# A fused decoder layer: the last down product in column halves, gates dealt anew between the last attention rows, and a mean copied out of its bank

### Which function is being tuned?

```python
def reference(x, ffn1_w_up, ffn1_w_down, ln1_g, ln1_b, w_in, b_gate, conv_w, conv_b,
              w_proj_attn, w_proj_conv, w_out, ln2_g, ln2_b, ffn2_w_up, ffn2_w_down,
              ln3_g, ln3_b):
    for l in range(DEPTH):
        x = layer_norm(ALPHA * x + 0.5 * swiglu(x, ffn1_w_up[l], ffn1_w_down[l]), ln1_g[l], ln1_b[l])
        mix = hybrid_mixer(x, w_in[l], b_gate[l], conv_w[l], conv_b[l],
                           w_proj_attn[l], w_proj_conv[l], w_out[l])
        x = layer_norm(ALPHA * x + mix, ln2_g[l], ln2_b[l])
        x = layer_norm(ALPHA * x + 0.5 * swiglu(x, ffn2_w_up[l], ffn2_w_down[l]), ln3_g[l], ln3_b[l])
    return x
```

### What was edited?

The last down product (tile 3) is computed in two halves of 256 columns, with the two halves overlapping: five outputs of the first half, then three pairs of one output of the second and one of the first, then the last five of the second. The weights that both halves use are kept, eight panels of them in the buffer of the attention values, the others in the ring. The first half's norm is placed between the products of the second, and GpSimd multiplies its rows with the root; the sums of the second half take the last row straight into the accumulation on TensorE instead of adding it on VectorE. The stores of tile 3 are then 16 of 256 columns, and those of tile 2 wait until the last weight panel has landed.

At the end of tile 3's attention, all eight attention gates are computed before and between the last rows' drains (four before), in the buffers of the convolution as well, and the first two projections run side by side with their last block last (not shown in the diff below, which is cut to its core). In the other tiles one gate stands behind each of the four last pieces. In the last norm of tiles 0 and 1, ScalarE copies the mean out of its PSUM bank, and the bank is free with the copy.

```diff
@@ -178,6 +184,11 @@
 
+def mean_kept(t, li):
+
+    return t < 2 and li == 2
+
+
 def rows_of(t):
...
@@ -366,9 +377,14 @@
         out += [("X", t)] + rows + [("X", None)]
-        gp = [(k, t, c, u) for (k, c, u) in GP_ORDER] if t < 3 else gp_side(0, 4)
-        tail = last[0] + gp[0:1] + last[1] + last[2] + gp[1:3] + last[3] + gp[3:4]
-        gp = gp[4:]
+        gp = [(k, t, c, u) for (k, c, u) in GP_ORDER] if t < 3 else gp_side(0, 8)
+        if t < 3:
+            tail = []
+            for x in last:
+                tail += x + [gp.pop(0)]
+        else:
+            tail = gp[0:3] + last[0] + gp[3:4] + last[1] + gp[4:6] + last[2] + gp[6:7] + last[3] + gp[7:8]
+            gp = gp[8:]
         if t < 3:
...
@@ -377,13 +393,27 @@
     out += with_norm(held, 3, 1, 2, 0, False) + [("E",) + u for u in held]
-    units = stage_ffn(3, 2)
+    units = stage_ffn(3, 2)[:2 * NJ]
     last = []
     for i, x in enumerate(units):
         last += [x] + ([("LF", 3, 1, (i - 3) // 2)] if 3 <= i < 19 and i % 2 else []) + ([("PL",)] if i == 2 * NJ - 1 else [])
     out += with_norm(last, 2, 2, 32, 2)
-    out += [("LM", 3, 2), ("LR", 3, 2)] + [(k, 3, 2, c) for c in range(8) for k in ("LX", "LF")]
-    return out
+    def final(n, half):
+        return [("F", n, part, half) for part in range(2)]
+
+    for n in range(LEAD):
+        out += final(n, 0)
+    for n in range(LEAD, 8):
+        out += final(n - LEAD, 1) + final(n, 0)
+    rest = [x for n in range(8 - LEAD, 8) for x in final(n, 1)]
+    for i, x in enumerate(rest):
+        if i == 2:
+            out.append(("FM", 0))
+        if 3 <= i:
+            out += [("FX", 0, c) for c in range(8) if c + 3 == i]
+        out.append(x)
+    out += [("FX", 0, c) for c in range(len(rest) - 3, 8)]
+    return out + [("FM", 1)] + [("FX", 1, c) for c in range(8)]
 
...
@@ -638,10 +690,39 @@
 
+            def final_down(n, part, half):
+                unit = ("F", n, part, half)
+                if part == 0:
+                    b, before = any_bank(unit, ("resid", "F", n, half))
+                    open_bank(before)
+                else:
+                    b = bank_of[unit] = bank_of["F", n, 0, half]
+
+                def first(k):
+                    if (n, half) == (0, 0) and part == 1 and k >= 8:
+                        e.wait_ge(*at("hid", 3, 2, 11 + k))
+                if (n, half) == (0, 0):
+                    e.wait_ge(*at("hid", 3, 2, 10 + 8 * part))
+                group(unit, b, lambda k: hF[:, 11 * part + k, cols(half)], first, part == 0, part == 1, TH)
+
+            def final_sums(half):
+                rest = [(late[:, cols(half)], ("acc", "F", half, 6 + (half == 0), 0)),
+                        (late[:, T:2 * T][:, cols(half)], ("acc", "F", half, 6 + (half == 0), 1))]
+                own = [(xfc(3, 2, 7)[:, cols(half)], ("resid", "F", 7, half)), (sq(7)[:, cols(half)], ("sq", "F", half, 7))]
+                for m in range(2):
+                    b, before = any_bank(("FM", half, m), ("xc", "F", half, 7) if m == 0 else ("lnd", "F", half))
+                    open_bank(before)
+                    e.wait_ge(*at(*rest[m][1]))
+                    ins = e.matmul(pbk[b][:, 0:TH], lhsT=onesf[:], rhs=rest[m][0], start=True, stop=(half == 0), skip_group_check=(half == 1))
+                    if half == 1:
+                        e.wait_ge(*at(*own[m][1]))
+                        ins = e.matmul(pbk[b][:, 0:TH], lhsT=onesf[:], rhs=own[m][0], start=False, stop=True, skip_group_check=True)
+                    ins.then_inc(*sig("mm", "FM", half, m))
+
             def norm_sums(t, li):
                 a1, a2 = accs(t, li)
                 for m, a in enumerate((a1, a2)):
-                    b, before = any_bank(("LM", t, li, m), (("xc", t, li, 7) if bare(t, li) else ("lnd", t, li, "nmr")) if m == 0 else ("lnd", t, li, "var"))
+                    b, before = any_bank(("LM", t, li, m), (("xc", t, li, 7) if bare(t, li) else ("mcp", t, li) if mean_kept(t, li) else ("lnd", t, li, "nmr")) if m == 0 else ("lnd", t, li, "var"))
                     open_bank(before)
...
@@ -868,10 +969,38 @@
 
+            def final_square(n, half):
+                e.wait_ge(*at("resid", "F", n, half))
+                wait_free(("tb", 2 + n % 2))
+                wait_free(("tb", 2 + n % 2, half))
+                if (n, half) != (7, 1):
+                    free["tb", 2 + n % 2, half] = ("acc", "F", half, max(1, n), 1)
+                e.activation(out=sq(n)[:, cols(half)], in_=xfc(3, 2, n)[:, cols(half)], func=AF.Square).then_inc(*sig("sq", "F", half, n))
+
+            def final_scale(half):
+                a1, a2 = late[:, cols(half)], late[:, T:2 * T][:, cols(half)]
+                e.wait_ge(*at("mm", "FM", half, 0))
+                e.activation(out=a1, in_=pbk[bank_of["FM", half, 0]][:, 0:TH], func=AF.Square).then_inc(*sig("msq", "F", half))
+                e.wait_ge(*at("lnd", "F", half))
+                e.activation(out=a2, in_=a2, func=AF.Ln, bias=epst[:, 0:1], scale=1.0).then_inc(*sig("rstd", "F", half, 0))
+                e.wait_ge(*at("rstd", "F", half, 0))
+                e.activation(out=a2, in_=a2, func=AF.Exp, scale=-0.5).then_inc(*sig("rstd", "F", half, 1))
+
+            def final_rows(half, c):
+                g0, b0 = V_LN[2]
+                x = xfc(3, 2, c)[:, cols(half)]
+                e.wait_ge(*at("xhp" if half == 0 else "xhat", "F", half, c))
+                e.activation(out=x, in_=x, func=AF.Identity, bias=vec[:, b0 + c:b0 + c + 1],
+                             scale=vec[:, g0 + c:g0 + c + 1]).then_inc(*sig("xfn", "F", half, c))
+
             def norm_scale(t, li):
                 a1, a2 = accs(t, li)
                 e.wait_ge(*at("mm", "LM", t, li, 0))
                 e.activation(out=a1, in_=pbk[bank_of["LM", t, li, 0]][:, :], func=AF.Square).then_inc(*sig("msq", t, li))
+                if mean_kept(t, li):
+                    wait_free(("tb", 2))
+                    free["tb", 2] = ("lnd", t, li, "nmr")
+                    e.copy(out=tb[2][:], in_=pbk[bank_of["LM", t, li, 0]][:, :]).then_inc(*sig("mcp", t, li))
                 e.wait_ge(*at("lnd", t, li, "var"))
...
@@ -960,8 +1089,11 @@
                 wait_free(("tb", i))
+                if i > 3:
+                    for name, *after in (("co", 3, 7), ("tap", 3, 7, 0), ("halo_out", 3, 7)):
+                        e.wait_ge(*at(name, *after))
                 free["tb", i] = ("gy", t, c, 1) if t == 3 and u == 1 else ("mrg", t, c)
-                e.activation(out=tb[i][:], in_=pbk[bank_of["GA", t, c, u]][:, :], func=AF.Tanh,
+                e.activation(out=gates[i][:, 0:T], in_=pbk[bank_of["GA", t, c, u]][:, :], func=AF.Tanh,
                              bias=hb[:, 8 * u + c:8 * u + c + 1], scale=0.5).then_inc(*sig("sga", t, c, u))
...
@@ -1066,6 +1204,60 @@
 
+            def final_add_square(half, n):
+                a2 = late[:, T:2 * T][:, cols(half)]
+                e.wait_ge(*at("sq", "F", half, n))
+                if n == 1:
+                    e.tensor_tensor(out=a2, in0=sq(0)[:, cols(half)], in1=sq(1)[:, cols(half)], op=ALU.add).then_inc(*sig("acc", "F", half, 1, 1))
+                else:
+                    e.wait_ge(*at("acc", "F", half, n - 1, 1))
+                    e.tensor_tensor(out=a2, in0=a2, in1=sq(n)[:, cols(half)], op=ALU.add).then_inc(*sig("acc", "F", half, n, 1))
+
+            def final_resid(n, half):
+                a1 = late[:, cols(half)]
+                x = xfc(3, 2, n)[:, cols(half)]
+                e.wait_ge(*at("mm", "F", n, 1, half))
+                e.wait_ge(*at("xfn", 3, 1, n))
+                e.scalar_tensor_tensor(out=x, in0=pbk[bank_of["F", n, 1, half]][:, 0:TH], scalar=0.5 * C_FFN if tanh_form(3, 2, NJ - 1) else C_FFN,
+                                       in1=x, op0=ALU.mult, op1=ALU.add).then_inc(*sig("resid", "F", n, half))
+                if (n, half) != (7, 1) and n > 0:
+                    e.wait_ge(*at("resid", "F", n, half))
+                    if n == 1:
+                        e.tensor_tensor(out=a1, in0=xfc(3, 2, 0)[:, cols(half)], in1=x, op=ALU.add).then_inc(*sig("acc", "F", half, 1, 0))
+                    else:
+                        e.wait_ge(*at("acc", "F", half, n - 1, 0))
+                        e.tensor_tensor(out=a1, in0=a1, in1=x, op=ALU.add).then_inc(*sig("acc", "F", half, n, 0))
+                if n > 1:
+                    final_add_square(half, n - 1)
+                if (n, half) == (7, 0):
+                    final_add_square(half, 7)
+
+            def final_centre(half, c):
+                x = xfc(3, 2, c)[:, cols(half)]
+                e.tensor_tensor(out=x, in0=x, in1=pbk[bank_of["FM", half, 0]][:, 0:TH], op=ALU.subtract).then_inc(*sig("xc", "F", half, c))
+
+            def final_stats(half):
+                a1, a2 = late[:, cols(half)], late[:, T:2 * T][:, cols(half)]
+                e.wait_ge(*at("msq", "F", half))
+                if half == 1:
```

(136 more changed lines are left out.)

2 lines of the change are left out of this document (added).

### Where does the old version spend its time?

One profiled execution on the slowest core, in us unless ns is written; L12 is line 12 of the kernel. 1 busy time (PEld: TensorE's weight loads), 2 busy tenths in 40 slices (PEclk: granted clock), 3 DMA queues, 4 the chain that ended last, 5 costly groups with the idle time before them and its releaser, 6 DMA issues.

```text
span 1817.5 us, 30864 instructions; the slowest of 8 cores (1810.9 to 1817.5 us)
## 1 busy us (share of the span) xinstructions
PE 1750.3 (96%) x9712; PEld 877.7 (48%) x9712; DVE 1057.2 (58%) x1977; ACT 734.4 (40%) x1574; POOL 238.6 (13%) x456
## 2 busy tenths in 40 slices
PE   6999999999999999999999998999999999999996
PEld 2444544444644444444555544554455555554442
DVE  1135456557555676555667676765567777547345
ACT  1114333354432333253544444445355665543332
POOL 2111111111111111111111101111111110011110
PEclk9999999999999999999999999999999999999998
DMA  9999998899779899999777966988995555379993
GB/s 163 172 170 150 203 167 139 158 199 166 130 136 151 132 170 188 156 199 171 130 131 130 149 117 122 179 140 175 185 152 94 106 105 94 70 131 189 156 176 91
DMA packets 85596, 270.08 MB, mean 149 GB/s; under 512 B 9408, under 2 KB 12480, under 8 KB 85440
## 3 DMA queue, kind: packets, MB, share of 16 engines
q0 software_dynamic: 67056, 234.45, 77.8%
q1 hardware_dynamic: 18384, 33.64, 5.9%
HBM read 485.70 MB, written 16.78 MB: 276 GB/s over the span
## 4 chain that ended last, share of the span: by engine, by line
PE 88%; DVE 4%; DMA 3%; issue 2%; ACT 2%; DVEq 0%; POOL 0%; ACTq 0%; POOLq 0%; SPq 0%
PE pb L595 38%; PE scr L595 35%; PE pb L726 3%; DMA ring<-wpk 2%; PE scr L708 2%; PE scr L674 2%; PE pb L753 2%; PE pb L748 1%; PE pb L674 1%; PE scr L647 1%; DMA KT<-spill 1%; PE scr L710 1%; DVE bm L1166 1%; PE scr L800 0%; DVE tb L1017 0%
## 5 line engine op out<-in xcount | busy, mean ns | idle before, releaser
L595 PE MATMUL pb<-xb,ring 128*128 128x512 bf16 x2512 | 583.3, 380 | 5.7 <-DVE acc L1092 2.5
L595 PE MATMUL scr<-xb,ring 128*128 128x512 bf16 x2144 | 494.4, 382 | 23.8 <-POOL kmT L1325 13.9
L1311 POOL DMA_DIRECT2D ring<-wpk x440 | 232.8, 530 | 1522.6 <-PE scr L595 561.3
L595 PEld LDWEIGHTS pb<-xb,ring 128*128 128x128 bf16 x2512 | 238.7, 98 | 272.6 <-issue 10.0
L595 PEld LDWEIGHTS scr<-xb,ring 128*128 128x128 bf16 x2144 | 208.1, 98 | 269.9 <-issue 35.7
L595 PE MATMUL pb<-hF,ring 128*128 128x512 bf16 x796 | 179.8, 379 | 0.0
L595 PE MATMUL scr<-hF,ring 128*128 128x512 bf16 x756 | 169.5, 379 | 0.0
L869 ACT ACTIVATE tb<-xf 128x512 f32<-128x512 f32 x80 | 50.5, 632 | 235.6 <-DVE xf L1055 202.7
L595 PEld LDWEIGHTS pb<-hF,ring 128*128 128x128 bf16 x796 | 76.3, 98 | 85.6
L916 ACT ACTIVATE P<-scr,bias 128x256 bf16<-128x256 f32 (+1 forms) x240 | 89.7, 483 | 58.1 <-DVE bias L1188 52.2
L595 PEld LDWEIGHTS scr<-hF,ring 128*128 128x128 bf16 x756 | 72.7, 98 | 83.2 <-issue 0.6
(11 more groups left out here) (154 smaller groups left out, 1863.9 us busy)
## 6 DMA issues: line engine op xcount, KB each, us to landing
ring<-wpk POOLq DMA_DIRECT2D x440, 512.0 KB, 9.2
spill<-xf SPq DMA_DIRECT2D x32, 256.0 KB, 10.8
xf<-xT SPq DMA_DIRECT2D x3, 2048.0 KB, 26.8
hF<-spill SPq DMA_DIRECT2D x24, 256.0 KB, 9.7
outT<-xf SPq DMA_DIRECT2D x24, 256.0 KB, 9.8
xb<-xT POOLq DMA_DIRECT2D x3, 1024.0 KB, 13.8
xf<-xT SPq DMA_DIRECT2D x8, 256.0 KB, 7.9
KT<-spill SPq DMA_DIRECT2D x8, 256.0 KB, 9.4
```

The costliest lines, as they stand in the source:

```text
L595: ins = e.matmul(pbk[b][:, :], lhsT=w[:, c0:c0 + 128], rhs=rhs(i), start=(opens and i == 0), stop=(closes and i == last), skip_group_check ...
L1311: e.dma_start(out=ring[slot][:], in_=src).then_inc(*landed("slot%d" % slot, gi))
```

### How fast was the old version?

| | |
|---|---|
| median of 3 runs | 1818.66 us (1816.07 to 1822.3) |
| the profiled execution's own time | 1819.05 us |
| its span (slowest core; cores 1810.9 to 1817.5 us) | 1817.5 us |
| TensorE matmul busy | 1750.3 us, 96% |
| VectorE busy | 1057.2 us, 58% |
| ScalarE busy | 734.4 us, 40% |
| GpSimd busy | 238.6 us, 13% |
| share of TensorE in the chain that ended last | 88% |
| share of VectorE, DMA, ScalarE in that chain | 4%, 3%, 2% |

### What was expected?

The prediction took TensorE, busy 96% of the span, to bound the kernel. Gains of 4.9 (mean), 4.5 and 1 (gates) and net 6 us (tail) sum to 16.4 us, 1802 us; with an allowance 1803 us, range 1797 to 1811.

### Did it help?

The edit hardly moved the run time (-0.37%).

The changed kernel takes 1812.41 us (median of 7 runs, 1810.55 us the lowest), the kernel before 1818.66 us. The ratio is 0.9963 with a 95% interval of 0.9953 to 0.9973: 6.25 us or 0.37% faster, where 1803 us were forecast. In some executions of every kernel some cores run at a lower granted clock and take longer; each of the two medians holds one of them, above 1980 us, which the ratio leaves out.

The account below looks back on a forecast made before the run.

Parts of the forecast that it names:

- That every microsecond TensorE gains in its stream comes off the end: Whole kernel: with TensorE busy 96% of the span, any stall taken out of its stream shortens the total time.
- what returns elsewhere: Allowance for gains lost again at other places, not named: the forecast time was set at 1803 us instead of 1802 us.
- Gates of tile 3: End of the last attention stage: gates ahead of and between the drains fill TensorE's waits of 2.62 and 1.39 us; 4.5 us.
- Gates of the other tiles: Ends of the earlier tiles' attention: moving gates there was added as a gain of 1 us, a guess.
- The mean, copied out of its bank by ScalarE: Last norm, two tiles: bank freed before the root, ending waits of 2.47 and 0.76 us and 1.6 us of slowness; 4.9 us.
- The tail, the last down product in column halves: After TensorE's last product: 11.2 us in place of 18.8 us, less 0.7 and 1.0 us that TensorE pays; net 6 us.
- The way to the other side, GpSimd's products of 256 columns at over 3 us each: Tail: eight slow products delay ScalarE, the tail waits some 18 us longer, about 1821 us; chance of slower 0.02.

### Why the prediction missed

1803 us were forecast, 1812.4 us came, outside the range of 1797 to 1811 us. The direction was right. **The main cause: eight rows of the residual, 256 KB each, that tile 3 reads back from memory come too late, because the new gates bring the output projection forward by more than they bring the loads forward.** TensorE waited 10.3 to 11.2 us on every core for the norm's sums that need them (0.5 to 1.7 us before), and ran slowly behind the wait, in which the granted clock was 0.62 of full speed on average: 9.7 + 2.4 = 12.1 us lost. With only tile 3's gates put back, the kernel took 1806.5 us, 6 us faster than with the whole change. With all eight rows reloaded 8.6 us earlier, into a buffer that is free sooner, the wait fell to 2.75 to 4.0 us on seven cores and to nothing on one, and 8.6 of the 12.1 us came back. With six of the eight rows not reloaded it took 1798.6 us, and no core lost anything there.

- **That every microsecond TensorE gains in its stream comes off the end: the step that failed.** The forecast took "a stall taken out of its stream comes off the end" from TensorE's share of 96% of the span. But at one place a second limit ran 0.5 to 1.7 us behind TensorE, the reload: at most 35 us from its first issue to its last landing, with the DMA engines busy all of that time. This wait stood in the list of TensorE's waits before the change (1.46 of the 3.3 us for the sums of tile 3's norms), and the forecast has no term for it. Before, 17.0 us lay between the first load's issue and the output projection; after, 8.6 us. The forecast left 1 us "for what returns elsewhere", and 12.1 us returned.
- **Gates of tile 3 (between and ahead of the last attention rows), forecast 4.5 us:** the stretch up to the output projection shrank by 5.7 us, both waits are gone, so this was right in place and a little short in size. Net of what they caused, the gates cost 6 us.
- **Gates of the other tiles, a guess of 1 us:** too small. On core 2 the waits of 0.93, 1.71 and 0.82 us ahead of the last attention products are gone, 3.5 us in all. The stretches that end behind the last drains of tiles 0, 1 and 2 shrank by 1.1, 2.6 and 2.8 us, 6.5 us with the mean's part in the last two.
- **The mean, copied out of its bank by ScalarE, forecast 4.9 us:** the mechanism was right, since both waits went (0.76 and 2.43 us on core 2), the size was not. Two new waits of 0.51 and 0.97 us came within 10 us of the second. The forecast counted 1.6 us for slow matmuls behind the second wait, from the row of core 5; they were slow on four of the eight cores (2.95 to 3.50 us for eight, against 1.89 us on the others). That leaves some 1.7 us on core 2 and up to 3.3 us on core 5. Mean and other gates together were forecast at 5.9 us and measured at 6.5 us: the one was too large and the other too small, and that the sum came out is luck.
- **The tail, the last down product in column halves, forecast net 6 us:** measured 5.8 us from the sums of tile 2's last norm to the end; with the tail put back alone the kernel took 1817.9 us, 5.5 us more. From TensorE's last product to the end 12.0 us were left (forecast 11.2, before 18.8), 0.8 us more than forecast, and TensorE paid about 1.0 us (6.8 less 5.8, across cores) instead of 1.7 us. The two misses cancel.
- **The way to the other side, GpSimd's products of 256 columns at over 3 us each:** they took 0.82 us each in the median, and ScalarE waited 1.1 us for them in all.

With the measured sizes the gains would add up to 18.0 us (12.2 + 5.8) where 16.4 us were forecast. The 12.1 us of the late rows, for which the forecast had 1 us, leave 5.9 us of them.

### What carries over to other kernels?

Before counting a stall taken out of the busiest engine as gained, list what that engine will reach sooner, and for each such place ask how far behind the next limit runs: a wait of one or two microseconds for it in the profile before says how near it is. A load that waits for its buffer starts when the buffer's last reader is done; a change of order that packs these readers just ahead of the load's user takes away the time that hid the load, and here, with the DMA engines already full, nothing made up for it. Rows of one core show a mechanism, but its price, a fallen clock above all, has to be read on several cores.

### What did the hardware show?

- In a stretch in which the DMA engines were busy all of the time, how long eight loads of 256 KB took hardly depended on how closely they were issued: from the first issue to the last landing at most 34.9 us when issued over 19.0 us, 36.6 us over 10.6 us, and 36.8 us over 4.2 us.
- Fewer bytes gave no steady gain: with a quarter of them 30.7 to 32.7 us on six cores and 19.9 us on two in the changed kernel, and 25.9 us instead of 34.9 us on core 2 of the kernel before. Two loads of 256 KB, as many bytes as that quarter, took 12.8 us.
- The wait of 11 us cost 2.4 us more through the clock: the four matmuls of the sums took 3.75 us in place of 1.96 us.
- After one and the same wait of 2.4 us in one execution, eight matmuls took 1.89 us on four cores and 2.95 to 3.50 us on the other four. One core's row can therefore overstate or miss 1.6 us.
- The stretches of one kernel are alike on all eight cores to a few hundredths of a microsecond where no DMA and no clock step is in them (192.70 us, 57.48 us), so a table of stretches shows effects of 1 us that the time of the kernel can't. Where such a clock step is in the stretch its lengths fall into two groups (183.5 and 185.0 us), and the median over the cores can be off by 0.7 us.
